# Strassen quarter products in v and in the MLP, and an eleventh weight slab loaded ahead, in a kernel of two two-layer blocks

## What was changed

- In v of the first mixer (for head pairs 1 to 7) and in the `hidden` slab of the six looped steps of each MLP, the product is cut into 2 x 2 quarters and built from seven quarter products in place of eight. VectorE makes the sums of weight quarters for every slab (partly in place) and the sums of activation quarters once; ScalarE copies partial results out of PSUM between the products, and VectorE joins them. For v a quarter product is 4 matmuls of 192 columns, for the MLP 8 matmuls of 128 columns.
- In each layer of the second block slab 7 goes to a region made of the second part of the normalised rows and of the buffer of expert outputs, in two transfers, after the sums of the second norm; the region that held slab 7 now takes slab 10. The gathered rows of the experts are laid out anew so that the first piece stays clear of that region.
- The first mixer sums its chunks in the order 0 to 7; one semaphore is merged into another.

```diff
-BESIDE = {2: SPARE, 3: FAR, 5: TABLE, 7: NEAR}
+BESIDE = {2: SPARE, 3: FAR, 5: TABLE, 7: ONCE, 10: NEAR}
...
-HEAD_ORDER = (0, 2, 4, 6, 1, 3, 5, 7)
+HEAD_ORDER = tuple(range(KD))
...
-    tmp = sb("tmp", 2048)
+    work_rows = sb("work_rows", KD * S + 2048)
+    hT, tmp = work_rows[:, 0:KD * S], work_rows[:, KD * S:]
...
-    def xs(k):
-        return (hT if k < 4 else tmp)[:, HOME * (k % 4):HOME * (k % 4) + HOME]
+    def xs(k, col, n):
+
+        at = KD * P * (col // P) + P * k + col % P
+        return work_rows[:, at:at + n]
...
                 sp.wait_ge(mix_ready, lay * 3 + 3)
-                load_rest(7)
+                load_rest(10)
                 load_slabs((8, 9))
-                for m in range(POOL, MIDDLE * GROUP_SLABS, 2):
+                sp.wait_ge(x_summed, lay * 2 + (FIRST_NORM + 2))
+                n, src = slab(7)
+                ring.wait_free(sp, n)
+                for part, cols in zip(ring.tile(n), (slice(0, CUT), slice(CUT, SLAB))):
+                    sp.dma_start(part, src[:, cols]).then_inc(landed[ONCE], 16)
+                load_slabs((11,))
+                for m in range(POOL + 2, MIDDLE * GROUP_SLABS, 2):
                     load_slabs((m, m + 1))
                 sp.wait_ge(t_table, lay + 1)
...
+            def partial(n, src):
+                sc.activation(seven[n], src, ACT.Copy).then_inc(s_copied, 1)
+            quarters = tmp_a.rearrange("p (k t) -> p k t", k=4)
             with act.Fori(0, 2) as i:
                 for jj in range(3):
-                    relu(2 + jj, n + 3 + 2 * jj, i, i * 3)
+                    for q, (e, src) in enumerate(((0, seven_a), (2, seven_c), (1, seven_a), (3, seven_a))):
+                        act.wait_ge(s_product, i * 12 + (4 * BY_SEVEN + 24 * l + 4 * jj + q + 1))
+                        partial(e, src)
+                    ring.wait_done(act, n + 3 + 2 * jj, i)
+                    act.wait_ge(act_ready, i * 3 + (8 * l + 2 + jj))
+                    sc.activation(quarters[:, 2:4, 0:P], seven_a, ACT.Copy).then_inc(relu_ready, 1)
...
+            def part_v(c, n, r, product, b):
+
+                act.wait_ge(s_product, 4 * (c - 1) + product)
+                sc.activation(v_part[n], bank(b)[:, 0:HALF_A], ACT.Copy, scale=tok_root[:, r:r + 1]).then_inc(s_copied, 1)
...
+                if now and before:
+                    copy_q(c, 0)
+                    part_v(c, 0, 0, 1, 0)
+                    prob(c - 1, 2)
+                    part_v(c, 2, 1, 2, 1)
+                    prob(c - 1, 3)
+                    part_v(c, 1, 0, 3, 0)
...
+            def token_sums():
+
+                b = [[h3[:, 4 * k:4 * k + 4, P * t:P * t + P] for t in range(2)] for k in range(2)]
+                own.inc(ve.tensor_tensor(h_sum[0], b[0][1], b[0][0], ALU.subtract))
+                own.step(ve.tensor_tensor(h_sum[2], b[1][1], b[0][1], ALU.subtract))
+                own.step(ve.tensor_tensor(h_sum[1], b[1][1], h_sum[0], ALU.subtract))
+                own.step(ve.tensor_tensor(h_sum[3], b[1][0], h_sum[1], ALU.subtract))
+
+            def weight_sums(slab, i):
+
+                ring.wait_landed(dve, slab, i)
+                ring.wait_done(dve, slab - 2, i)
+                w = wcols(slab)
+                a11, a12, a21 = w[:, 0:4, 0:S], w[:, 4:8, 0:S], w[:, 0:4, S:2 * S]
+                own.step(ve.tensor_tensor(w_sum[0], a21, w[:, 4:8, S:2 * S], ALU.add))
+                own.inc(ve.tensor_tensor(w_sum[1], w_sum[0], a11, ALU.subtract))
+                own.step(ve.tensor_tensor(a21, a11, a21, ALU.subtract))
+                own.step(ve.tensor_tensor(w_sum[2], a12, w_sum[1], ALU.subtract))
+                dve.sem_inc(s_summed, 1)
+
+            def joined(jj, slab, i):
+
+                quarters = tmp_a.rearrange("p (k t) -> p k t", k=4)
+                ring.wait_done(dve, slab, i)
+                dve.wait_ge(s_copied, i * 12 + (4 * BY_SEVEN + 24 * l + 4 * jj + 4))
+                own.inc(ve.tensor_tensor(quarters[:, 0:2, 0:P], seven_b, seven[0], ALU.add))
+                own.inc(ve.tensor_tensor(quarters[:, 0:2, P:S], seven_c, seven[1], ALU.add))
+                own.step(ve.tensor_tensor(quarters[:, 2:4, P:S], seven[2], seven[3], ALU.add))
+                dve.wait_ge(relu_ready, i * 3 + (8 * l + jj + 3))
+                ring.wait_done(dve, n + 2 * jj, i)
+                ve.scalar_tensor_tensor(out=act3[(2 + jj) % 3], in0=tmp_a, scalar=0.0, in1=tmp_a, op0=ALU.max,
+                                        op1=ALU.mult).then_inc(act_ready, 1)
...
+            token_sums()
             squared(0)
             squared(1)
             with dve.Fori(0, 2) as i:
-                close = own.loop(i, 54)
+                close = own.loop(i, 75)
                 for jj in range(3):
+                    weight_sums(n + 3 + 2 * jj, i)
                     modulate(2 * jj, i)
-                    squared(2 + jj, i, i * 3)
                     modulate(2 * jj + 1, i)
+                    joined(jj, n + 3 + 2 * jj, i)
...
+            def weight_sums(c):
+
+                slab = A_QKV + 3 * c + 2
+                ring.wait_landed(dve, slab)
+                if c >= 3:
+                    ring.wait_done(dve, slab - 6)
+                w = wcols(slab, WIDTH_A)
+                b12, b22 = w[:, 0:4, HALF_A:], w[:, 4:8, HALF_A:]
+                own.step(ve.tensor_tensor(v_sum[c % 2][0], b12, w[:, 0:4, 0:HALF_A], ALU.subtract))
+                own.inc(ve.tensor_tensor(b12, b22, b12, ALU.subtract))
+                own.step(ve.tensor_tensor(v_sum[c % 2][1], b22, v_sum[c % 2][0], ALU.subtract))
+                own.step(ve.tensor_tensor(v_last(ring.tile(slab)), w[:, 4:8, 0:HALF_A], v_sum[c % 2][1], ALU.subtract))
+                dve.sem_inc(s_summed, 1)
+
+            def join_v(c):
+
+                v = [v_a[c % 2][:, r].rearrange("p g f -> p (g f)") for r in range(NT)]
+                ring.wait_done(dve, A_QKV + 3 * c + 2)
+                dve.wait_ge(s_copied, 4 * c)
+                if c >= 2:
+                    dve.wait_ge(pv_done, 4 * (c - 1))
+                for n, cols, at in ((0, slice(0, HALF_A), 256), (1, slice(HALF_A, WIDTH_A), 0)):
+                    ve.scalar_tensor_tensor(out=v[0][:, cols], in0=bank(1)[:, at:at + HALF_A], scalar=tok_root[:, 0:1],
+                                            in1=v_part[n], op0=ALU.mult, op1=ALU.add)
+                ve.tensor_tensor(v[1][:, HALF_A:], v_part[2], v_part[3], ALU.add).then_inc(v_joined, 1)
...
+                if 0 < c < KD:
+                    join_v(c)
+                if c == 0:
+                    row_sums()
+                if c + 1 < KD:
+                    weight_sums(c + 1)
...
+            def hidden_by_seven(jj, slab, i):
+
+                ring.wait_landed(pe, slab, i)
+                pe.wait_ge(relu_ready, i * 3 + (8 * l + jj + 2))
+                pe.wait_ge(s_summed, i * 3 + (BY_SEVEN + 6 * l + jj + 1))
+                w = wcols(slab)
+                a = [[w[:, 4 * k:4 * k + 4, S * f:S * f + S] for k in range(2)] for f in range(2)]
+                b = [[h3[:, 4 * k:4 * k + 4, P * t:P * t + P] for t in range(2)] for k in range(2)]
+
+                def product(out, left, right, start=False):
+
+                    for o in range(2):
+                        for k in range(4):
+                            e = te.matmul(out[:, o, :], left[:, k, P * o:P * o + P], right[:, k, :],
+                                          start=(start and o == 0 and k == 0), stop=False, skip_group_check=True)
+                    return e
+                copied = 4 * BY_SEVEN + 24 * l + 4 * jj
+                product(seven_a, a[0][0], b[0][0], start=True).then_inc(s_product, 1)
+                product(seven_c, w_sum[0], h_sum[0], start=True).then_inc(s_product, 1)
+                pe.wait_ge(s_copied, i * 12 + (copied + 1))
+                product(seven_a, w_sum[1], h_sum[1]).then_inc(s_product, 1)
+                product(seven_b, a[0][1], b[1][0], start=True)
+                pe.wait_ge(s_copied, i * 12 + (copied + 3))
+                product(seven_a, a[1][0], h_sum[2]).then_inc(s_product, 1)
+                product(seven_c, w_sum[2], b[1][1])
+                pe.wait_ge(s_copied, i * 12 + (copied + 4))
+                product(seven_a, a[1][1], h_sum[3]).then_inc(slab_done, 1)
...
-                    hidden(2 + jj, n + 3 + 2 * jj, i, i * 3)
+                    hidden_by_seven(jj, n + 3 + 2 * jj, i)
...
                     down(1 + jj, n + 4 + 2 * jj, i, i * 3)
...
+                if i == 1 and c >= 2:
+                    pe.wait_ge(v_joined, c - 1)
...
+            def project_v(c, i):
+
+                slab, n, t = A_QKV + 3 * c + 2, 6 * c + i, v_sum[c % 2]
+                w = wcols(slab, WIDTH_A)
+                x = [[h3[:, 4 * k:4 * k + 4, P * r:P * r + P] for k in range(2)] for r in range(2)]
+                outs = [bank(0)[:, 0:HALF_A], bank(1)[:, 256:256 + HALF_A], bank(1)[:, 0:HALF_A]]
+
+                def product(out, left, right, start=False):
+
```

(116 more changed lines are left out.)

21 lines of the change are left out of this document (10 added, 11 removed).

## The computation

```python
def first_block(x, ...):
    h = x
    for i in range(DEPTH):                       # DEPTH = 2
        y = rms_norm(h, norm1[i])
        y = mixer_a(y, ...) if i == 0 else mixer_b(y, ...)
        h = h + y
        h = h + mlp_sq_relu(rms_norm(h, norm2[i]), mlp_w1[i], mlp_w2[i])
    return h

def mixer_a(h, w_qkv, q_gain, k_gain, w_o, cos, sin):
    qkv = (h @ w_qkv).reshape(B, S, A_GROUPS, 3, A_HEADS, HEAD_DIM)   # 256 x 1024 by 1024 x 9216
    # per group: normalised, rotated q and k, windowed attention over v; groups merged; @ w_o

def second_block(x, c, positions, ...):
    for l in range(DEPTH):
        # modulated norm, retention + differential attention + gated linear attention, @ w_out
        idx, gates = route(h2, router_w, router_b)
        y = moe(h2, idx, gates, w_gate[l], w_up[l], w_down[l])   # every expert: silu(x @ gate) * (x @ up) @ down
        x = x + gt2 * y
    return x
```

## The kernel as it stood

| | |
|---|---|
| median of three runs | 2180.89 us |
| span of the profiled execution | 2176.4 us (its engines' own time; the launches' times were 2176.53 to 2181.89) |
| TensorE matmuls | 2067.1 us busy, 95% of the span |
| TensorE weight loads | 1292.6 us, 59%, overlapping the matmuls |
| VectorE | 806.1 us, 37% |
| ScalarE | 291.6 us, 13% |
| DMA | 625.38 MB, mean 287 GB/s |

### One profiled run, no edit

One profiled execution on the slowest core, in us unless ns is written; L12 is line 12 of the kernel. 1 busy time (PEld: TensorE's weight loads), 2 busy tenths in 40 slices (PEclk: granted clock), 3 DMA queues, 4 the chain that ended last, 5 costly groups with the idle time before them and its releaser, 6 DMA issues.

```text
span 2176.4 us, 23317 instructions
## 1 busy us (share of the span) xinstructions
PE 2067.1 (95%) x9698; PEld 1292.6 (59%) x9698; DVE 806.1 (37%) x1717; ACT 291.6 (13%) x576; POOL 0.2 (0%) x4
## 2 busy tenths in 40 slices
PE   8999999999999999999999998888999999998788
PEld 5666668888888888866744333333557634433333
DVE  3443533455322255535452322212265432222212
ACT  1222321000100000032311000000224101000000
POOL 0000000000000000000000000000000000000000
PEclk9999999999999999999999999999999999999999
DMA  8333344488744488743479999999934599999997
GB/s 321 117 116 121 145 163 177 158 306 302 273 155 147 162 306 302 262 165 126 177 304 425 428 427 426 428 427 427 399 133 162 215 415 419 429 426 428 428 428 319
DMA packets 117574, 625.38 MB, mean 287 GB/s; under 512 B 5728, under 2 KB 8416, under 8 KB 85344
## 3 DMA queue, kind: packets, MB, share of 16 engines
q1 hardware_dynamic: 116464, 619.06, 71.4%
q10 hardware_dynamic: 1008, 4.87, 0.6%
HBM read 622.86 MB, written 1.05 MB: 287 GB/s over the span
## 4 chain that ended last, share of the span: by engine, by line
PE 80%; DMA 15%; DVE 3%; ACT 1%; issue 1%; SPq 0%; DVEq 0%
PE ps L1998 15%; PE ps L2556 13%; PE ps L2073 12%; PE ps L2035 10%; PE ps L2594 8%; DMA ring<-in_w_up 8%; DMA arena<-in_w_up 7%; PE ps L2239 5%; PE ps L2232 3%; PE ps L2389 2%; PE ps L2126 1%; PE ps L2574 1%; DVE arena L1820 1%; PE ps L2531 1%; PE ps L2096 1%; PE ps L2116 1%
## 5 line engine op out<-in xcount | busy, mean ns | idle before, releaser
L1998 PE MATMUL ps<-hT,ring 128*128 128x256 f32 x1408 | 309.8, 381 | 3.6 <-ACT tmp L803 2.4
L1998 PEld LDWEIGHTS ps<-hT,ring 128*128 128x128 f32 x1408 | 268.0, 191 | 41.8 <-issue 3.1
L2073 PE MATMUL ps<-ring,hT 128*128 128x384 f32 x768 | 257.8, 490 | 2.4 <-DMA ring<-in_a_wqkv 2.4
L2556 PE MATMUL ps<-ring,hT 128*64 128x512 f32 x608 | 204.4, 640 | 46.5 <-DMA arena<-in_w_up 18.5
L2035 PE MATMUL ps<-arena,ring 128*128 128x256 f32 x1024 | 224.7, 379 | 0.0
L2035 PEld LDWEIGHTS ps<-arena,ring 128*128 128x128 f32 x1024 | 193.6, 189 | 28.0
L2073 PEld LDWEIGHTS ps<-ring,hT 128*128 128x128 f32 x768 | 143.1, 191 | 94.2 <-DMA ring<-in_a_wqkv 3.0
L2556 PE MATMUL ps<-ring,tmp 128*64 128x512 f32 x608 | 187.4, 592 | 0.0
L2594 PE MATMUL ps<-ring,arena 128*64 128x512 f32 x640 | 170.9, 599 | 11.8 <-DMA ring<-in_w_down 9.0
L2556 PEld LDWEIGHTS ps<-ring,hT 128*64 128x64 f32 x608 | 61.0, 146 | 168.9 <-issue 160.9
L2556 PE MATMUL ps<-arena,hT 128*64 128x512 f32 x320 | 152.2, 619 | 0.0
(11 more groups left out here) (362 smaller groups left out, 2080.6 us busy)
## 6 DMA issues: line engine op xcount, KB each, us to landing
ring<-in_mlp_w SPq DMA_DIRECT2D x32, 2048.0 KB, 13.0
ring<-in_w_gate SPq DMA_DIRECT2D x30, 2048.0 KB, 35.1
ring<-in_w_up SPq DMA_DIRECT2D x30, 2048.0 KB, 35.6
arena<-in_w_mod SPq DMA_DIRECT2D x24, 2048.0 KB, 9.8
ring<-in_w_down SPq DMA_DIRECT2D x24, 2048.0 KB, 36.8
arena<-in_w_gate SPq DMA_DIRECT2D x20, 2048.0 KB, 31.0
arena<-in_w_up SPq DMA_DIRECT2D x20, 2048.0 KB, 33.0
ring<-in_a_wqkv SPq DMA_DIRECT2D x24, 1536.0 KB, 6.3
```

What stands on the lines that cost most here:

```text
L1998: e = te.matmul(out[:, j, :], w[:, k, c0 + 128 * j:c0 + 128 * j + 128], src[:, k, :], start=(k == order[0]), stop=(k == order[-1]))
L2073: e = te.matmul(bank(r)[:, 0:WIDTH_A], h3[:, k, r * P:(r + 1) * P], weights[:, k, :], start=(k == HEAD_ORDER[0]), stop=(k == HEAD_ORDER[-1]))
L2556: e = te.matmul(bank(b)[SB * h:SB * h + SB], xs(k)[:, col:col + SB], slabs.tile(m + h).rearrange("p (k n) -> p k n", k=KD)[:, k, :], start ...
```

## Timing with the edit

Faster: a run takes 1.2% less time than it did.

The changed kernel takes 2153.81 us (median of four runs, 2151.45 to 2156.92) against 2180.62 us of the kernel before (four runs beside them): 26.8 us less; the ratio is 0.9883 with a 95% interval of 0.9868 to 0.9897, which is 22.5 to 28.8 us. The profiled execution spans 2155.1 us, before 2176.4; these two single executions differ by 21.3 us.

What follows compares the result with a forecast made beforehand. TensorE was taken to bound the changed products, transfers the experts' stages. MLP 8.5 us, v 9 and slab 9.8, together 27, less 5 for waits, gave 2159 us, range 2142 to 2174.

Steps and rivals of the forecast that it cites:

- That TensorE alone bounds the MLP and the mixer: Hidden slabs and q, k, v: matmuls run with almost no idle time before them and carry the chain.
- The price of a 128-column record: MLP hidden slab: 119 ns a record as in the gather, not 110; 112 records take 13.3 us against 13.97.
- the forecast for the MLP: Twelve hidden slabs, each 0.7 us less with seven products: 8.5 us gained.
- The price of a 192-column record: v in the mixer: about 169 ns, interpolated between 119 and 220; 56 records take 9.5 us against 10.7.
- The forecast of 9 us for v: First mixer: v falls from 10.7 to 9.5 us in each of seven head pairs, 9 us together.
- The 5 us taken off for waits of the products on copies and joins: MLP and mixer: 5 us lost to waits on ScalarE's copies and VectorE's longer queue in the mixer.
- That an eleventh slab loaded ahead is worth 2.1 MB at 428 GB/s: Experts' stages, bound by transfers: 2.1 MB moved ahead saves 4.9 us a layer, 9.8 us for two.
- The rival: Looped steps and head pairs: weight loads, exposed copies and joins cost 3 us each, ending about 2211 us; slower: 0.04.

## Review

### Why the total was right and its parts were not

Main cause: the seven quarter products in place of eight made the kernel faster; the eleventh weight slab loaded ahead added nothing that the runs can show. The products take TensorE 1.31 us less in each of twelve looped hidden slabs of the MLPs and 1.21 us less in each of seven head pairs of the first mixer, 24.2 us in the chain of waits, where the kernel's time fell by 26.8 us (interval 22.5 to 28.8). With the MLP part alone undone the changed kernel took 2170.37 us in place of 2153.81, with the v part alone undone 2163.82, with the eleventh slab alone undone 2154.82, so the three are worth 16.6, 10.0 and 1.0 us, and of these only the last lies within the spread of the runs.

- **That TensorE alone bounds the MLP and the mixer: right.** In a hidden slab 112 records of 111.6 ns (12.50 us) replaced 64 of 215.8 ns (13.81 us), and the next piece followed at once, with the down slabs on either side unchanged at 13.87.
- **The price of a 128-column record, 119 ns from the gather of the experts' rows: wrong, and the largest error among the terms of the products.** It measured 111.6 ns, 3.4% over half of a 256-column record. The 119 was the gather's busy time over its count. Its bursts are only 32 records long, and the end of each burst is in the sum: by estimate 31 spacings of 111.6 ns and a last record of 277 ns, the gather's mean, make 3.74 us, and such a burst took 3.77 us in the chain. The forecast also priced the old record at 220 ns, busy time over count, where the chain has 215.8; that pulled the other way, but less. So the forecast for the MLP was 8.5 us where the chain shows 15.7. By the Trainium skill (TensorE: Matmul & The Clock Gate, section LDWEIGHTS), loading the weights of a matmul takes its columns divided by 1.2, in ns; for 128 columns that is an estimate of 107 ns, close to the 107.9 ns that half of a 256-column record would take. The trace leaves open whether the load sets the price: a record with its load came every 111.6 ns, but the weight load's own record shows 192 ns.
- **The price of a 192-column record, 169 ns interpolated: a little high.** It measured 162.5 ns, just over half of the 322.5 ns of 384 columns. The forecast of 9 us for v still came close to the 8.5 in the chain, since it had also priced the old record too high, at 336 ns from busy time over count.
- **The 5 us taken off for waits of the products on copies and joins: wrong.** No piece of the chain shows any. A copy of a partial result takes ScalarE 0.38 us and is covered by a product of 1.8 us that does not need it, and the join has until the down slab after next. In the mixer the head pair's period fell by 1.21 us where v itself fell by 1.22.
- **That an eleventh slab loaded ahead is worth 2.1 MB at 428 GB/s, 9.8 us for two layers: wrong.** The experts' stages of the changed kernel took 438.75 and 440.11 us, against 438.13 and 440.83 before. The 2.1 MB did land early (15.95 against 13.86 MB by the start of the stage), but in the following 140 us the transfers moved 1.69 MB less (56.49 against 58.18), and after that both kernels move the same. The region of the eleventh slab serves once; when that slab is consumed ten slots are left as before, and loads can be ahead of TensorE by ten slabs and no more. With ten or eleven ahead the queue issues nothing for the same 15.6 us, because the slots for the next slabs are in use. With ten, some 8.0 MB were then still under way (an estimate from the loads issued and the bytes moved) and covered the wait; with eleven some 6.5 MB were, the transfers ran out, and the rate fell to 221 GB/s. With fewer slabs ahead each slab counts: with the kernel before held to nine ahead a stage took 443 us, with eight 447. That is 3.9 and 3.8 us for the ninth slab in the two layers, and 4.9 and 2.3 us for the tenth.
- **The rival, that short matmuls cost their weight load and that copies and joins are exposed: did not happen.** The load's record of 192 ns did not set the spacing of 111.6 ns, and no copy or join stands in the chain of a hidden slab.

The total of 2159 us was near 2153.81 in good part by luck, because errors cancelled: the MLP part was 7 us too small and 5 us were taken off for waits that did not come, while the slab's 9.8 us were not there.

My first account of the slab was also too coarse: I took 428 GB/s as what the stretch could carry and expected that holding back the tenth slab would cost at most 1.5 us. The kernel then took 4.7 us more. With nine or eight slabs ahead, where no transfers run out, the stretch carries 58.66 MB in 140 us, 419 GB/s, so with ten slabs ahead only 0.5 MB was left to regain. With that number a stage with eight ahead was put at about 447 to 448 us, and the two measured 446.96 and 446.85. That also speaks against the held loads costing time by blocking the queue: two slabs held at one point would then have cost no more than one, 443 us.

What stays open is whether the eleventh slab's remaining lead of 0.4 MB, 143 us into the stage, is worth anything at the end. At 428 GB/s it would be 0.9 us a layer, which the spread of the runs hides.

### What to carry to other kernels

Price an instruction from a long unbroken run of its kind in the chain of waits, not from the busy time of short bursts; that decided here whether seven products for eight gain one twentieth or one tenth of a slab. Work for helper engines was free here because a product that does not need the copy stands between a product and its consumer. A transfer made earlier was worth its bytes here only while the loads under way outlasted the longest wait for a free buffer: look, inside the bandwidth-bound stretch, for dips in the DMA rate that fall together with the issuing queue waiting on consumers, before adding a buffer that serves once.

### What the runs showed of the hardware that I had not expected

At the start the same first projection took 7.12 us in two profiled executions (the changed kernel and the one with v undone) and 5.43 in the five others. Before and after, from the chain:

```profile
12.01 5.43 PE ps L2073 x16
```

```profile
12.26 7.12 PE ps L2255 x16
```

Summing order is not the reason, since the kernel with the slab part undone has the new order and took 5.43. The granted clock differs. Windows of the changed kernel, then of the one with the slab part undone (us, busy us of PE, PEld, DVE, ACT, POOL, then PEclk, DMA share, GB/s):

```profile
12.00:17.50 5.50, 5.24 (x11) 3.04 (x12) 0.00 (x0) 0.00 (x0) 0.00 (x0) 0.69 0.78 277
17.50:24.00 6.50, 6.50 (x42) 5.18 (x41) 0.95 (x6) 0.00 (x0) 0.00 (x0) 0.97 1.02 433
```

```profile
12.00:17.50 5.50, 4.92 (x15) 2.96 (x16) 0.00 (x0) 0.00 (x0) 0.00 (x0) 1.00 0.72 253
17.50:24.00 6.50, 6.50 (x38) 5.25 (x37) 1.95 (x12) 0.00 (x0) 0.00 (x0) 0.79 1.01 428
```

The clock fell from its upper level of 2.4 GHz to the lower of 1.2 in either kernel. In the changed kernel that was during the projection (0.50 from 14 to 16 us), in the other some 8 us later, when the projection was over (0.50 from 22 to 24 us). Before the projection TensorE had waited for the first slab, 2.82 and 2.76 us in the two executions with 7.12 and 1.97 to 2.63 us in the five others; whether that decides it no run shows. The two kernels with the slab part or the MLP part undone run the same projection and took 5.43, so these 1.7 us seem to belong to the execution and not to the code; with one profiled execution of each kernel that is not shown. With the first slab's landing, 0.25 us later than before, and sums and projections that differ little, they make up the 1.95 us by which the changed kernel's head pairs begin later. Its mixer's lead of 6.56 us at the first output product (316.20 against 322.76) is 8.51 us without them, the 8.5 us of the head pairs.
